# Even tap order in both projection sweeps, and one channel chunk of a depthwise convolution on GpSimd

### Which function is being tuned?

```python
mod = silu(c) @ ada_w + ada_b                 # shift1, scale1, gate1, shift2, scale2, gate2
h = rms_norm(x, norm_mix) * (1 + scale1) + shift1
q, k, v, u = split(h @ w_in)                  # 512, 128, 128, 1024 columns
q, k = rope(rms_norm(q)), rope(rms_norm(k))   # per head of 64
attn = softmax(q k^T / 8) v                   # 8 heads on 2 key-value heads
a = u[:, :512] * sigmoid(u[:, 512:])
y = depthwise_conv(a, conv_w, width=31, pad=15) + conv_b
conv = silu(layer_norm(y))                    # over 512 channels
x = x + gate1 * (concat(attn, conv) @ w_out)
...                                           # then 16 experts with SwiGLU, expert choice
```

### What does the change do?

In the sweeps the counts of taps between other operations are changed; first-sweep counts rise, and in the second sweep the taps between a tile's rotation and its sum of squares go to other places. The mean, squares and variance of the second span are put before the last tile's turning. Four of the eight transfers and steps of the third modulation set are put into the second sweep, and the last load of x is issued before the last of the second set. In the third span ScalarE's first taps are dropped: VectorE makes all 31 taps of three chunks (93 instructions), GpSimd all 31 of the fourth, as a product and a sum, kept behind VectorE's taps by a semaphore. Buffers are moved to make room.

```diff
+    tap_part = put("tap_part", [P, SPANS[2][1]], F32, Z1 + 79360)
...
-        STAT_BANK = (((3, 0, SS_TOK),), ((6, 0, FIRST),), ((4, 0, 512), (5, 512, SP_TOK - FIRST)))
+        STAT_BANK = (((3, 0, SS_TOK),), ((3, 0, FIRST),), ((4, 0, 512), (5, 512, SP_TOK - FIRST)))
...
             load_ada1(6)
+            load_x(4)
             load_ada1(7)
-            load_x(4)
...
+            sp.wait_ge(qkv_ready, 2 * 4)
+            load_ada2(0)
+            load_ada2(1)
             sp.wait_ge(h_kept, 32)
             sp.wait_ge(qkv_ready, 2 * 6)
...
+            sp.wait_ge(qkv_ready, 2 * 8)
+            load_ada2(2)
+            load_ada2(3)
+            sp.wait_ge(qkv_ready, 2 * NT)
+            for k in range(4, KC):
+                load_ada2(k)
...
+            o, n = SPANS[2]
+            c = CC - 1
+            pool.wait_ge(rotated, NT)
+            pool.wait_ge(t_ready[(n_turns[0] - 1) % 2], (n_turns[0] - 1) // 2 + 1)
+            pool.tensor_scalar(c_t[2][:, c, :], a_t[:, c, o:o + n], taps[:, c, 0:1], cols[:, ROW_CB + c:ROW_CB + c + 1],
+                               ALU.mult, ALU.add).then_inc(pool_taps, 1)
+            for k in range(1, TAPS):
+                pool.wait_ge(pool_taps, k)
+                pool.wait_ge(conv_done[2], (CC - 1) * k)
+                pool.tensor_scalar(tap_part[:, :], a_t[:, c, o + k:o + k + n], taps[:, c, k:k + 1], None, ALU.mult).then_inc(pool_parts, 1)
+                pool.wait_ge(pool_parts, k)
+                pool.tensor_tensor(c_t[2][:, c, :], c_t[2][:, c, :], tap_part[:, :], ALU.add).then_inc(pool_taps, 1)
...
             for p in range(1, NPAIR):
+                if p == NPAIR - 2:
+                    act.wait_ge(u_gated, CC * p)
+                    first_tap(1)
                 if p + 1 < NPAIR:
                     square_x(p + 1)
                     norm_x(p + 1)
                 sigmoid(p, 0)
-                if p == NPAIR - 2:
-                    act.wait_ge(u_gated, CC * p)
-                    first_tap(1)
...
-            for q in range(NT - 2, NT):
-                for i in range(2):
-                    high_out(q, i)
+            for i in range(2):
+                high_out(NT - 2, i)
+            squares(1)
+            for i in range(2):
+                high_out(NT - 1, i)
             for n in range(4):
                 gate_row_out(n)
-            act.wait_ge(u_gated, CC * NPAIR)
-            first_tap(2)
-            squares(1)
+            root(1)
             copy_rows(2)
-            root(1)
...
                 if q == 6:
                     variance(0)
+                    mod_step(2, 0, ada2[0], 3)
+                if q == 7:
+                    mod_step(2, 1, ada2[1], 3)
+                if q == NT - 1:
+                    mod_step(2, 2, ada2[2], 3)
+                    mod_step(2, 3, ada2[3], 3)
+            pe.wait_ge(root_ready, 1)
+            mean(1)
             for i in range(2):
                 turn_q(NT - 2, i)
-            for k in range(2):
-                mod_step(2, k, ada2[k], 3)
+            variance(1)
             for i in range(2):
                 turn_q(NT - 1, i)
             pe.wait_ge(qkv_copied, NT)
             for n in range(4):
                 gate_row(n)
-            for k in range(2, 6):
+            for k in range(4, KC):
                 mod_step(2, k, ada2[k], 3)
-            mean(1)
-            for k in range(6, KC):
-                mod_step(2, k, ada2[k], 3)
-            variance(1)
...
+            TAP_ORDER[2] = [(c, k) for k in range(TAPS) for c in range(CC - 1)]
...
-                a = (9, 4, 11, 5, 2, 4, 5, 2, 3) if p < NPAIR - 2 else (9, 3, 9, 5, 2, 3, 4, 2, 1)
+                a = ((9, 8, 13, 5, 2, 8, 5, 2, 3), (9, 8, 12, 5, 2, 7, 4, 2, 2), (8, 2, 10, 3, 2, 4, 4, 1, 3))[p - 1]
...
-            run(8)
+            run(9)
             gate_u(p, 1)
...
-            TILE_TAPS = ((3, 3, 3), (3, 3, 3), (1, 2, 1), (2, 3, 1), (2, 3, 1), (2, 3, 1), (2, 3, 1), (2, 3, 1), (2, 3, 1), (2, 3, 0))
+            TILE_TAPS = [(12, 4, 4), (3, 4, 3), (0, 3, 1)] + 5 * [(0, 4, 2)] + [(0, 3, 2), (0, 0, 0)]
...
+                if q == NT - 1:
+                    assert taps_made[0] >= len(early_taps)
+                    centre(1)
                 rotate_cos(q)
...
-            run(2)
             for i in range(2):
                 low_out(NT - 1, i)
-            run(len(early_taps) - taps_made[0])
-            centre(1)
-
-
-            AHEAD = 1
+            dve.wait_ge(rotated, NT)
+
+
+            AHEAD = 0
...
-            LATE = CC * (TAPS - AHEAD)
+            LATE = (CC - 1) * (TAPS - AHEAD)
```

More of the change, by code:

```diff
@@ L173, in encoder_layer @@
     rot2 = put("rot2", [P, 10, HD], F32, Z3 + 17920)
-    ada2_at = [Z1, Z1 + 8192] + [Z1 + 32768 + 8192 * i for i in range(KC - 2)]
+    ada2_at = [Z2 + 24576, Z2 + 32768, Z1, Z1 + 8192] + [Z1 + 32768 + 8192 * i for i in range(KC - 4)]
     ada2 = [put(f"ada2_{k}", [P, 4 * ADA_BLOCK], F32, ada2_at[k]) for k in range(KC)]
@@ L184, in encoder_layer @@
     inv_rows = put("inv_rows", [P, 2, P], F32, Z1 + 77824)
-    sums = put("sums", [P, 2, QPK], F32, Z1 + 79360)
-    inv = put("inv", [P, 2, QPK], F32, Z1 + 79392)
-    sq_c = [put(f"sq_c{i}", [P, CC, SPANS[i][1]], F32, o) for i, o in enumerate((Z2 + 32768, Z1 + 20480, Z1 + 45056))]
+    sums = put("sums", [P, 2, QPK], F32, Z1 + 78848)
+    inv = put("inv", [P, 2, QPK], F32, Z1 + 78880)
+    tap_part = put("tap_part", [P, SPANS[2][1]], F32, Z1 + 79360)
+    sq_c = [put(f"sq_c{i}", [P, CC, SPANS[i][1]], F32, o) for i, o in enumerate((None, Z1 + 20480, Z1 + 45056)) if i]
+    sq_c = [a_t[:, :, A_SAMPLE:A_SAMPLE + SS_TOK]] + sq_c
     rt_c = [put(f"rt_c{i}", [P, SPANS[i][1]], F32, o) for i, o in enumerate((Z2 + 70656, Z1 + 27648, Z2 + 88064))]
@@ L320, in encoder_layer @@
         gate_rows_copied = sem("gate_rows_copied")
+        pool_taps = sem("pool_taps")
+        pool_parts = sem("pool_parts")
         conv_done = [sem(f"conv_done{s}") for s in range(len(SPANS))]
@@ L554, in _, with load_ada2 @@
             sp.dma_start(w_qkv[:, FIRST_QKV:KC, :], w_view[:, FIRST_QKV:KC, 0:NQKV]).then_inc(wqkv_loaded[1], 16)
+            def load_ada2(k):
+                sp.dma_start(ada2[k][:, :], ada_view[k, :, ada_cols(2)]).then_inc(ada_loaded[k // 2], 16)
+            sp.wait_ge(qkv_ready, 2 * 4)
+            load_ada2(0)
+            load_ada2(1)
             sp.wait_ge(h_kept, 32)
@@ L673, in _ @@
                 last.then_inc(rot2_ready, 1)
+            o, n = SPANS[2]
[10 more added lines that the diff above has]
+                pool.tensor_tensor(c_t[2][:, c, :], c_t[2][:, c, :], tap_part[:, :], ALU.add).then_inc(pool_taps, 1)
             for span in range(len(SPANS)):
-                pool.wait_ge(conv_done[span], CC * TAPS)
+                pool.wait_ge(conv_done[span], (CC - 1 if span == 2 else CC) * TAPS)
             pool.memset(aff_h[:, :, 1:4:2, :], 0.0).then_inc(padding_made, 1)
@@ L1312, in mean @@
                 for c in range(CC):
-                    pe.wait_ge(conv_done[s], CC * (TAPS - 1) + c + 1)
+                    if s < 2:
+                        pe.wait_ge(conv_done[s], CC * (TAPS - 1) + c + 1)
+                    elif c < CC - 1:
+                        pe.wait_ge(conv_done[s], (CC - 1) * (TAPS - 1) + c + 1)
+                    else:
+                        pe.wait_ge(pool_taps, TAPS)
                     for b, c0, c1 in STAT_BANK[s]:
@@ L1373, in _ @@
             pe.wait_ge(gate_rows_copied, 4)
-            pe.wait_ge(root_ready, 1)
             def scores(n):
@@ L1405, in weigh @@
                     pe.wait_ge(mixed, s - 1)
-                if s == 0 and pair == 0:
-                    pe.wait_ge(root_ready, 2)
                 if s == 1 and pair == 0:
@@ L1428, in _ @@
             mod_turn(2, 7)
+            pe.wait_ge(root_ready, 2)
             scores(1)
@@ L1832, in tap @@
                 else:
-                    dve.wait_ge(conv_done[s], CC if s and k == 1 else tap_at[s][c, k - 1] + 1)
+                    dve.wait_ge(conv_done[s], CC if s == 1 and k == 1 else tap_at[s][c, k - 1] + 1)
                     dve.scalar_tensor_tensor(out=c_t[s][:, c, :], in0=a_t[:, c, bass.ds(k + o, n)], scalar=taps[:, c, bass.ds(k, 1)],
@@ L1870, in _ @@
                 run(2)
-            run(2 * EARLY - 8)
             gate_u(0, 2)
+            run(2)
             gate_u(0, 3)
+            run(2 * EARLY - 10)
             dve.wait_ge(u_gated, CC)
             for p in range(1, NPAIR - 1):
-                a = (9, 4, 11, 5, 2, 4, 5, 2, 3) if p < NPAIR - 2 else (9, 3, 9, 5, 2, 3, 4, 2, 1)
+                a = ((9, 8, 13, 5, 2, 8, 5, 2, 3), (9, 8, 12, 5, 2, 7, 4, 2, 2), (8, 2, 10, 3, 2, 4, 4, 1, 3))[p - 1]
                 run(a[0])
```

### What does the profiler show before the change?

How to read it: one execution, slowest core, us unless ns; L and a number is a source line. 1 busy time by engine, 2 the same in 40 slices (tenths; PEclk the granted TensorE clock), 3 DMA queues, 4 the chain that set the end, 5 groups by cost and what they waited for, 6 DMA issues and landing times.

```text
span 1490.6 us, 28087 instructions
## 1 busy us (share of the span) xinstructions
PE 1389.1 (93%) x10481; PEld 1080.0 (72%) x10481; DVE 1107.1 (74%) x1571; ACT 860.5 (58%) x1456; POOL 193.3 (13%) x201
## 2 busy tenths in 40 slices
PE   3999999799988999994899999999999999999996
PEld 1988987458877877772577777777777777777774
DVE  1776878879977984449687787877878778777874
ACT  2745345467778773224566567656666566665671
POOL 0000022200000001210101221112111221012200
PEclk9899999799999999996899999999999999999998
DMA  9622201500020012237788988889888988889851
GB/s 365 240 85 86 86 1 70 214 3 2 2 114 1 2 43 99 103 124 282 288 264 286 315 285 292 294 277 314 297 277 295 307 286 294 285 288 312 285 185 18
DMA packets 114311, 285.57 MB, mean 192 GB/s; under 512 B 10693, under 2 KB 16937, under 8 KB 110664
## 3 DMA queue, kind: packets, MB, share of 16 engines
q1 hardware_dynamic: 106568, 263.73, 50.3%
q0 software_dynamic: 7680, 20.98, 5.9%
HBM read 261.61 MB, written 23.07 MB: 191 GB/s over the span
## 4 chain that ended last, share of the span: by engine, by line
PE 78%; DVE 11%; ACT 4%; POOL 2%; DMA 2%; issue 2%; SPq 0%; DVEq 0%; ACTq 0%; POOLq 0%
PE banks L1577 13%; PE banks L1582 12%; PE banks L1578 12%; PE banks L1602 12%; PE banks L1458 5%; PE banks L1272 5%; PE banks L1386 4%; PE banks L1413 4%; DVE c_t L1834 3%; PE banks L1396 3%; POOL rot L672 1%; ACT qk L857 1%; DMA ada<-in_ada_w 1%; PE banks L1635 1%; PE banks L1188 1%
## 5 line engine op out<-in xcount | busy, mean ns | idle before, releaser
L2196 DVE TENSOR_TENSOR low<-raw,high 128x1024 fp32r<-128x1024 f32 x384 | 447.7, 1218 | 1.0
L1092 ACT ACTIVATE high<-raw 128x1024 fp32r<-128x1024 f32 x384 | 380.6, 1052 | 8.8 <-issue 8.1
L1834 DVE SCALAR_TENSOR_TENSOR c_t<-a_t,taps,c_t 128x256 f32<-128x256 f32 (+2 forms) x360 | 217.6, 659 | 0.3
L1577 PE MATMUL banks<-high,x_hi 128*128 128x512 f32 x512 | 208.4, 407 | 0.0
L1578 PE MATMUL banks<-high,x_lo 128*128 128x512 f32 x512 | 200.0, 391 | 0.0
L1582 PE MATMUL banks<-low,x_hi 128*128 128x512 f32 x512 | 158.4, 390 | 1.1 <-DVE low L2196 1.1
L1577 PEld LDWEIGHTS banks<-high,x_hi 128*128 128x128 f32 x512 | 96.1, 188 | 32.8 <-issue 13.6
L1602 PE MATMUL banks<-raw,xs_t 128*32 128x256 f32 x2048 | 118.6, 384 | 0.0
L1582 PEld LDWEIGHTS banks<-low,x_hi 128*128 128x128 f32 x512 | 96.0, 188 | 22.5 <-DVE low L2196 1.5
L1578 PEld LDWEIGHTS banks<-high,x_lo 128*128 128x128 f32 x512 | 96.3, 188 | 17.4
L1959 DVE TENSOR_REDUCE negmax<-banks 128x1 f32<-128x1024 f32 (+1 forms) x80 | 84.0, 1055 | 30.4 <-PE banks L1386 30.2
(11 more groups left out here) (262 smaller groups left out, 2668.5 us busy)
## 6 DMA issues: line engine op xcount, KB each, us to landing
raw<-in_w_gate SPq DMA_DIRECT2D x128, 512.0 KB, 4.6
raw<-in_w_up SPq DMA_DIRECT2D x128, 512.0 KB, 6.3
raw<-in_w_down SPq DMA_DIRECT2D x64, 1024.0 KB, 5.1
ada<-in_ada_w SPq DMA_DIRECT2D x24, 1024.0 KB, 7.9
x_in<-in_x_prompt SPq DMA_DIRECT2D x4, 1024.0 KB, 7.8
w_out_sb<-in_w_out SPq DMA_DIRECT2D x1, 4096.0 KB, 13.9
x_again<-in_x_prompt SPq DMA_DIRECT2D x4, 1024.0 KB, 5.8
out_prompt<-x SPq DMA_DIRECT2D x8, 512.0 KB, 2.6
```

Source lines behind the costliest of these rows:

```text
L1092: act.activation(high[c % RING][:, :], raw[ph][:, k, :], ACT.Copy).then_inc(hi_ready, 1)
L1577: pe.matmul(bank(b + h), s_hi_k, w_high[:, half], start=(k == 0), stop=False)
L1834: dve.scalar_tensor_tensor(out=c_t[s][:, c, :], in0=a_t[:, c, bass.ds(k + o, n)], scalar=taps[:, c, bass.ds(k, 1)], in1=c_t[s][:, c, :], o ...
L2196: dve.tensor_tensor(low[ph][:, k, :], raw[ph][:, k, :], high[c % RING][:, :].bitcast(F32), ALU.subtract).then_inc(lo_ready, 1)
```

### What were the times without the change?

| what | before |
|---|---|
| median of 3 runs | 1491.78 us (1490.41 to 1493.39) |
| the profiled execution: its time, its span | 1492.39 us, 1490.6 us |
| PE busy | 1389.1 us (93%) |
| DVE busy | 1107.1 us (74%) |
| ACT busy | 860.5 us (58%) |
| POOL busy | 193.3 us (13%) |
| taps with fused add (L1834) | 360 instructions, 217.6 us, mean 659 ns |

### Faster or slower?

Faster: a run takes 1.2% less time than it did.

| | before | after |
|---|---|---|
| median | 1491.88 us (4 runs, 1490.41 to 1493.39) | 1473.46 us (4 runs, 1472.8 to 1474.4) |
| ratio, 95% interval | | 0.9877 (0.986 to 0.9894) |
| span of the profiled execution | 1490.6 us | 1472.3 us |

What follows compares the result with a forecast made beforehand. It took the second sweep to be bound by a loop through VectorE, ScalarE and GpSimd, the prompt steps by TensorE. Terms 5 + 3 + 8 + 1 - 2 = 15 us gave 1477 us, range 1468 to 1487 us.

Steps and rivals of the forecast that it cites:

- Second sweep, 5 us forecast: Second sweep: taking two taps, 1.15 us, out of each tile's loop brings tiles towards TensorE's own time, saving 5 us.
- First sweep, 3 us forecast: First sweep: asking for the last load of x, 6.92 us on the path, one transfer sooner gives back about 3 us.
- Transition to attention, 8 us forecast: Between second sweep and attention: finishing the second span inside the sweep leaves gate rows and four modulation steps, saving 8 us.
- Attention, +1 and -2 us forecast: Attention: fewer VectorE taps give perhaps 1 us around the sample steps; taps stretched by GpSimd cost 2 us of new stalls.
- slower end: Prompt steps: GpSimd makes VectorE set the pace, some 1.2 us in each of 16, half the earlier gain lost: 1503 us.

### Why was the prediction right, and which terms it mis-sized?

The forecast was 1477 us (1468 to 1487 us); measured were 1473.46 us against 1491.88 us, a ratio of 0.9877 (0.986 to 0.9894). The main cause is the new order of work up to the first scores of attention: they start at 294.65 instead of 314.44 us, 19.8 us earlier. GpSimd's chunk is not the cause. Put alone into the kernel before, it gave 1491.41 us, a ratio of 0.9997 (0.9987 to 1.0006). With all four chunks on VectorE and the rest as changed, the kernel took 1475.05 us, so by the medians at most 1.6 of the 18.4 us are the chunk's.

**Second sweep, 5 us forecast: right.** The step was that two taps stand inside each tile's loop through VectorE, ScalarE and GpSimd, and that a tile can come down to TensorE's own time. The sweep lost 5.6 us, and TensorE went from 18.29 us busy in 20 us to 39.55 us in 40 us. Putting two taps back into the loop, out of a place where VectorE waits for ScalarE, took each of five tiles from about 10.1 to 11.1 us and the kernel to 1478.29 us. The tiles fell by less than the taps' 1.15 us, from 10.83 to 10.07 us: one of the moved taps now stands beside GpSimd's rotation, which is in the loop too, and stretched it from 3.2 to 3.5 us.

**First sweep, 3 us forecast: mis-sized.** It lost 7.6 us. The step said that the late load of x, on the path for 6.92 us, costs about 3 us. Two things were missing.
- The load cost more than its waits. Issuing it late again brought back waits of 2.2 and 0.5 us, and the kernel took 1478.14 us, 4.7 us more. The stretch took 31.90 instead of 27.10 us: 2.7 us idle and 2.1 us of slower matmuls (clock 0.95 instead of 1.00).
- The sum had no term for the sweep's start, where TensorE waited 2.4 us for a gating behind six taps. With the taps ahead of that gating again, the kernel took 1476.41 us and the first sweep ended 3.1 us later. Of that, 1.6 us was there when TensorE went on, and the rest came while the clock was 0.50 (its 1.2 GHz level) from 69 to 71 us and 0.71 up to 73 us.

**Transition to attention, 8 us forecast: a little high.** It lost 6.6 us. The step expected the taps and the second span's sums off the path, and about 5 us of gate rows and modulation steps to remain. Behind the last tile's turning the chain of waits came out nearly so: 13.8 us became 6.1 us. But the variance stayed on the path ahead of it, and the time from the last tile but one to the end of that turning grew by 1.1 us. TensorE had waited 5.6 us for the variance's squares, the clock was 0.61 in the stretch that followed, and the variance took 4.59 us, where it had taken 2.85 us. With the old order of these sums, but the taps still made in the sweep, the kernel took 1476.62 us. So the order gives about 3 us; the rest goes with the taps and the modulation steps that left this place, and which of the two gave how much stays open.

**Attention, +1 and -2 us forecast: the total held, the reason did not.** Attention took 1.2 us more. That VectorE stays just under TensorE's time was right: in 50 us of steady prompt steps TensorE was busy 50.00 us before, after, with the chunk alone and without it. A tap was 876 ns alone and 1053 ns beside GpSimd, so 25 taps took 25.4 us where 32 had taken 26.5 us. But the new stalls that were charged to this didn't show there. Four kernels with the very same attention code (the change, and three that reorder only earlier work) took 224.00, 222.14, 222.26 and 222.21 us for it, in one profiled execution each. A spread of 1.9 us without any change of code covers both terms, so neither is shown, nor that the 1.2 us are a cost of the chunk; that the two terms' sum came near is luck. Among the sample steps the change had a stretch at a lower clock, which the kernel with the late load of x, six microseconds behind, did not have (busy times, the clock after POOL; the change first):

```profile
404.00:408.00 4.00, 4.00 (x27) 3.35 (x27) 1.18 (x3) 2.32 (x11) 0.00 (x0) 0.57 0.93 323
```

```profile
410.00:414.00 4.00, 3.61 (x37) 2.80 (x37) 1.78 (x5) 3.61 (x18) 0.00 (x0) 1.00 0.88 309
```

Here 27 matmuls and 37 matmuls lie in 4 us, at 0.57 and 1.00. The kernel with the old order of the second span's sums had such a stretch too (0.62), and its attention took 224.36 us.

**The sum.** The forecast's slower end, in which GpSimd makes VectorE set the pace, didn't come: VectorE had 5.6 us of idle time in the 50. The four reversals of order (two taps back in the loop, the late load of x, the late gating, the old order of the sums) cost 4.8, 4.7, 2.9 and 3.2 us, 15.6 us of the 18.4 us together. In the profiled executions they start the first scores 6.8, 6.3, 4.3 and 2.7 us later, 20.1 us together, beside the change's 19.8 us; in the first three attention was then shorter by 1.8 us. Up to 0.6 us of such a figure is the spread of equal code: with the taps back in the loop, the second pair's projection, long before them, already started 0.6 us later. They were made one at a time, and need not add up.

The Trainium skill, "SBUF — State Buffer", section "Who interferes with whom", says that a VectorE instruction with two SBUF inputs contends with a GpSimd instruction that reads SBUF, and that a `tensor_reduce` does not. The trace agrees: the tap, with two such inputs, went from 876 to 1053 ns, and the reduction, which reads PSUM here, stayed at 1213 and 1212 ns.

### What carries over to other kernels?

Work that is put between other engines' steps costs nearly its full length where it stands inside the loop that sets the pace (1.06 us a tile for 1.15 us of taps), and can cost far less a few instructions later, where its engine waits anyway; so move it before moving it to another engine. Look at what runs beside the new place, too: here GpSimd's rotation, in the same loop, took 2.86 us beside no tap, 3.2 us beside one and 3.5 us beside two. Moving work to GpSimd pays only if the relieved engine sets the end: here TensorE did, and the stretched taps took back most of what VectorE was spared. A wait of TensorE can cost more than its length, so look at the granted clock of the stretch behind it: waits of 2.7 us cost 4.8 us with a clock of 0.95 over the stretch. It doesn't always: behind the same wait of 2.4 us the clock was 0.50 with the gating put back late and 1.00 with GpSimd's chunk alone.

### What was not expected of the hardware?

- A wait of 2.4 us at the start of the first sweep delayed the sweep's end by 3.1 us: the granted clock was 0.50 from 69 to 71 us and 0.71 from 71 to 73 us, when TensorE was busy all the time again, and 1.00 from 73 us. Waits of 2.7 us later in the sweep cost 4.8 us, at a clock of 0.95 over that stretch. Yet behind the same wait of 2.4 us in the kernel with GpSimd's chunk alone the clock was 1.00 from 69 to 71 us. What decides between the two is open.
- GpSimd's product of 128x640 took 2147 ns on average beside VectorE's taps (1882 ns at least). Its one product with a bias, at a time when VectorE did nothing, took 869 ns. How much of that is contention and how much the other form was not tried.
- Attention with the same code differed by 1.9 us between single executions of four kernels whose earlier work ended at another time. The changed kernel's own four runs spread over 1.6 us (1472.8 to 1474.4 us), so whether the earlier work decides this isn't shown.
